# Dense feed-forward of the second block: Strassen's seven block products in place of eight

**Profiler page.** The page is one execution under the profiler, slowest core; times in us unless marked ns, Lnnn a source line. Parts: engine busy times, 40 slices in busy tenths (PEclk is TensorE's granted clock), DMA queues, the critical chain, the costliest instruction groups (busy, mean ns, idle before and its releaser), DMA issues.

```text
span 1832.3 us, 22707 instructions
## 1 busy us (share of the span) xinstructions
PE 1692.3 (92%) x9967; PEld 896.6 (49%) x9967; DVE 435.6 (24%) x778; ACT 192.0 (10%) x327; POOL 40.5 (2%) x126
## 2 busy tenths in 40 slices
PE   8989987777999999999998999999999999898778
PEld 6679564343764444547653444454444444332223
DVE  2776532111642000036350010010010002010013
ACT  2352121111121000010210000000000000000001
POOL 5002000000000000000000000000000000000000
PEclk9999999898999999999999999999999999999899
DMA  7032659999665332361558999999999999999990
GB/s 280 4 125 86 244 240 421 422 422 406 256 242 183 138 138 69 115 241 61 212 206 316 405 417 421 419 429 415 399 424 423 419 421 428 418 422 420 420 410 32
DMA packets 97999, 548.29 MB, mean 299 GB/s; under 512 B 7985, under 2 KB 13218, under 8 KB 76914
## 3 DMA queue, kind: packets, MB, share of 16 engines
q1 hardware_dynamic: 94768, 540.67, 73.2%
q0 software_dynamic: 1664, 5.05, 0.8%
q10 hardware_dynamic: 1474, 1.19, 0.2%
HBM read 543.51 MB, written 1.05 MB: 297 GB/s over the span
## 4 chain that ended last, share of the span: by engine, by line
PE 72%; DMA 18%; DVE 6%; ACT 1%; issue 1%; ACTq 0%; SPq 0%; DVEq 0%
PE ps L2070 22%; PE ps L2126 12%; DMA ring<-in_exp_w 8%; DMA ring<-in_w_down 7%; PE ps L1830 5%; PE ps L2005 4%; PE ps L1979 4%; PE ps L2020 4%; PE ps L1877 3%; PE ps L1769 2%; PE ps L1541 2%; DMA work<-in_exp_w 2%; PE ps L1949 2%; PE ps L1917 2%; PE ps L1660 2%
## 5 line engine op out<-in xcount | busy, mean ns | idle before, releaser
L2070 PE MATMUL ps<-ring,xT 128*64 128x448 f32 (+2 forms) x2336 | 481.4, 559 | 28.8 <-DMA ring<-in_exp_w 24.9
L2070 PEld LDWEIGHTS ps<-ring,xT 128*64 128x64 f32 (+2 forms) x2336 | 198.4, 140 | 289.8 <-issue 287.5
L2126 PE MATMUL ps<-ring,work 128*32 128x512 f32 (+2 forms) x966 | 224.5, 614 | 11.5 <-DMA ring<-in_exp_w 11.5
L2956 DVE TENSOR_TENSOR work<-work,ps 128x448 f32<-128x448 f32 x40 | 34.4, 921 | 499.5 <-PE ps L2070 499.5
L2126 PEld LDWEIGHTS ps<-ring,work 128*32 128x32 f32 (+2 forms) x966 | 79.2, 138 | 145.2 <-issue 145.2
L1830 PE MATMUL ps<-xT,ring 128*128 128x256 f32 x384 | 86.0, 388 | 0.0
L1830 PEld LDWEIGHTS ps<-xT,ring 128*128 128x128 f32 x384 | 74.7, 195 | 10.6
L1979 PE MATMUL ps<-ring,work 128*128 128x512 f32 x176 | 77.6, 593 | 0.6 <-DVE work L2866 0.6
L2005 PE MATMUL ps<-ring,xT 128*128 128x512 f32 (+1 forms) x192 | 77.6, 557 | 0.2 <-ACT xT L1189 0.2
L2020 PE MATMUL ps<-ring,xT 128*128 128x512 f32 (+1 forms) x192 | 77.6, 557 | 0.0
L1747 PE MATMUL ps<-ring,work 128*32 128x256 f32 x944 | 59.5, 405 | 19.1 <-DMA ring<-in_w_up 18.0
(11 more groups left out here) (512 smaller groups left out, 1500.7 us busy)
## 6 DMA issues: line engine op xcount, KB each, us to landing
ring<-in_exp_w SPq DMA_DIRECT2D x173, 1792.0 KB, 19.2
work<-in_exp_w SPq DMA_DIRECT2D x19, 1792.0 KB, 20.1
ring<-in_w_down SPq DMA_DIRECT2D x32, 1024.0 KB, 18.4
ring<-in_w_up SPq DMA_DIRECT2D x31, 1024.0 KB, 20.1
ring<-in_dense_w SPq DMA_DIRECT2D x15, 2048.0 KB, 8.0
ring<-in_w_gate SPq DMA_DIRECT2D x28, 1024.0 KB, 17.2
ring<-in_w_in SPq DMA_DIRECT2D x6, 2048.0 KB, 13.7
ring<-in_w_in SPq DMA_DIRECT2D x8, 1104.0 KB, 15.8
```

Of the source, the lines that this page charges most:

```text
L2070: ins = mm(ps[at:at + width, b, 0:RUN_BLOCK], run_x(r)[:, k, at:at + width], w[m][:, i, b * RUN_BLOCK:(b + 1) * RUN_BLOCK], start=(k == 0) ...
L2126: ins = mm(ps[at:at + width, bank + n, :], turned[:, c * P + at:c * P + at + width], w[m][:, i * 512:(i + 1) * 512], start=(u == 0 and c = ...
```

**Timings so far.**

- time, median of 3 runs: 1830.05 us (1829.69 to 1835.26)
- the profiled execution's own time: 1834.11 us
- its span in the profile: 1832.3 us
- TensorE busy over the span: 1692.3 us (92%)
- DVE busy: 435.6 us (24%)
- ScalarE busy: 192.0 us (10%)
- mean DMA rate: 299 GB/s

**Computes.**

```
D_FF_DENSE = 2816                      # D_MODEL = 1024, SEQ = 256
def swiglu(h, w1, w3, w2):
    return (jax.nn.silu(h @ w1) * (h @ w3)) @ w2
...
x = layer_norm(DEEPNORM_ALPHA * x + f, ln2_g[i], ln2_b[i])     # f = swiglu(x, ...)
x = x + jax.nn.sigmoid(x @ ple_gate_w[i]) * (p[i] @ ple_w[i])
```

**Modification.** The dense stage is done by Strassen's scheme in the form of Winograd. x, w1, w3, w2 and the hidden rows are each cut into two by two blocks; four sums of left blocks, four sums of weight blocks (T1 to T4 up, U1 to U4 down) and seven sums of products stand in place of the eighth product. The weight sums are made on DVE, mostly in place in the ring. The six hidden units become four of 512 and two of 384 columns, taken in pairs; the turned hidden rows of all units are kept, and the w2 products come after all w1 and w3 products.

```diff
+        s1_x, s2_x, s4_x = cut(work, 6656, 4, P), cut(work, 7168, 4, P), cut(xn_flat, 1536, 4, P)
+        s_w2 = [[cut(work, at, 2, P) for at in ats] for ats in ((7680, 3584, 3840), (6656, 6912, 7168))]
+        c1, u2, u4, sum_0, sum_1 = (cut(work, 4096 + 512 * i, 512) for i in range(5))
+        hT_low, hT_high = cut(work, 7992, 16, S), cut(xn_flat, 0, 6, S)
...
-        UD = [512] * (FD // 512) + [FD % 512]
+        UD = [512] * 4 + [384] * 2
+        UD_AT = [sum(UD[:u]) for u in range(len(UD))]
+        DOWN = [4] * 5 + [2]
...
-        DENSE = [(what, u) for u in range(len(UD)) for what in ("w1", "w3", "w2")]
+        DENSE = [(what, 2 * g + i) for g in range(len(UD) // 2) for what in ("w1", "w3") for i in range(2)]
+        DENSE += [("w2", j) for j in range(len(DOWN))]
...
+        def blocks_of(m):
+
+            f = UD[2 * (m // 2)]
+            even, odd = [chunked(place(n), f) for n in dense_matrix(m)]
+            return even[:, 0:4, :], odd[:, 0:4, :], even[:, 4:8, :], odd[:, 4:8, :]
...
+        def product(i):
+
+            return ps[:, {1: 2, 2: 3, 3: 6, 6: 0, 5: 1, 7: 5, 4: 4}[i], :]
...
-            for u in range(len(UD)):
-                for t in range(TT):
-                    act.wait_ge(*(bp(f"up {u}") if t == 0 else read_dense("w3", u)))
-                    if u > 0:
-                        act.wait_ge(*bd(f"hidden {u - 1} {t}"))
-                    ba.raise_by(act.activation(hs[:, t, 0:UD[u]], ps[:, t, 0:UD[u]], ACT.Silu), f"silu {u} {t}")
+            da, dd, dp = dn["act"], dn["dve"], dn["pe"]
+            for m in range(6):
+                g, f = m // 2, UD[2 * (m // 2)]
+                act.wait_ge(*dp(f"P1 {m}"))
+                if m > 0:
+                    act.wait_ge(*dd(f"u2 {m - 1}"))
+                da.raise_by(act.activation(c1[:, 0:f], product(1)[:, 0:f], ACT.Copy), f"c1 {m}")
+                for q in range(4) if m % 2 == 0 else ():
+                    act.wait_ge(*dd(f"{('C11', 'C21', 'C12', 'C22')[q]} {m}"))
+                    da.raise_by(act.activation(quarter_of(g, q), quarter_of(g, q), ACT.Silu), f"silu {g} {q}")
+            act.wait_ge(*bp("pT 0"))
+            ba.raise_by(act.activation(pT_last, ps[:, 7, :].rearrange("p (k t) -> p k t", k=2), ACT.Copy), "pT 0")
+            act.wait_ge(*dp("Q1 5"))
+            act.wait_ge(*dd("u2 5"))
+            da.raise_by(act.activation(c1, product(1), ACT.Copy), "c1 w2")
...
-            before_ = None
-            for u in range(len(UD)):
...
-                    for k in range(KD):
-                        if (u, k) == (0, 4):
-                            pe.wait_ge(*ba(f"xT ffn 0 {2 * t + 1}"))
-                        ins = mm(ps[:, t, 0:UD[u]], xT[:, k, t * P:(t + 1) * P], chunked(place(n1), UD[u])[:, k, :],
-                                 start=(k == 0), stop=(k == KD - 1))
...
+            def up_product(m, i, left, right):
+
+                f = UD[2 * (m // 2)]
+                for k in range(4):
+                    ins = mm(product(i)[:, 0:f], left[:, k, :], right[:, k, :], start=(k == 0), stop=(k == 3))
+                    if (i, k) == (5, 0):
+                        ins.then_inc(used, 2)
+                dp.raise_by(ins, f"P{i} {m}")
...
+            def turn_quarter(g, q):
+
+                t, u = q % 2, 2 * g + q // 2
+                pe.wait_ge(*dd(f"{('C11', 'C21', 'C12', 'C22')[q]} {2 * g + 1}"))
+                if (g, q) > (0, 0):
+                    pe.wait_ge(*dd(f"hT {g} {q - 1}" if q else f"hT {g - 1} 3"))
+                v = quarter_of(g, q)
+                for c in range(UD[u] // P):
+                    ins = turn_(ps[:, 7, c * P:(c + 1) * P], v[:, c * P:(c + 1) * P], ident[:, :])
+                dp.raise_by(ins, f"turn {g} {q}")
...
+            def up_matrix(m):
+
+                even, odd = dense_matrix(m)
+                b11, b12, b21, b22 = blocks_of(m)
+                a11, a12, a21, a22 = xT[:, 0:4, 0:P], xT[:, 4:8, 0:P], xT[:, 0:4, P:S], xT[:, 4:8, P:S]
+                turned = m in (2, 4)
+                has(even)
+                pe.wait_ge(*(da(f"c1 {m - 1}") if m else ba("xT ffn 0 0")))
+                up_product(m, 1, a11, b11)
+                if turned:
+                    turn_quarter(m // 2 - 1, 0)
+                pe.wait_ge(*(dd(f"C11 {m - 1}") if m else ba("xT ffn 0 1")))
+                up_product(m, 2, a12, b21)
+                if m == 0:
+                    turn_tile(x_sb, bp, "xT ffn 0", 1, [bd("ln1 0 1")], 4)
+                if turned:
+                    turn_quarter(m // 2 - 1, 1)
+                has(odd)
+                pe.wait_ge(*(dd(f"C12 {m - 1}") if m else dd("S4 x")))
+                up_product(m, 3, s4_x, b22)
+                if turned:
+                    turn_quarter(m // 2 - 1, 2)
+                pe.wait_ge(*(dd(f"C22 {m - 1}") if m else dd("S3 x")))
+                pe.wait_ge(*dd(f"T3 {m}"))
+                up_product(m, 7, a21, b12)
+                if turned:
+                    turn_quarter(m // 2 - 1, 3)
+                pe.wait_ge(*dd(f"T2 {m}"))
+                up_product(m, 6, s2_x, b22)
+                pe.wait_ge(*dd(f"T4 {m}"))
+                pe.wait_ge(*(dd(f"C21 {m - 1}") if m else ba("xT ffn 0 3")))
+                up_product(m, 4, a22, b21)
+                if m > 0:
+                    pe.wait_ge(*dd(f"u4 {m - 1}"))
+                up_product(m, 5, s1_x, t1_of(UD[2 * (m // 2)]))
+
+            def down_part(j):
+
+                n = DOWN[j] // 2
+                b11, b12, b21, b22 = down_blocks(j)
+                a11, a12, a21, a22 = hidden_blocks(j)
+                s1, s2, s4 = s_w2[j % 2]
+                t1, t2 = u_sums(n)
+                last = j == len(DOWN) - 1
+
+                def part(i, left, right):
+                    for k in range(n):
+                        ins = mm(product(i), left[:, k, :], right[:, k, :], start=(j == 0 and k == 0), stop=(last and k == n - 1))
+                    if last or i in (2, 5):
+                        dp.raise_by(ins, f"Q{i} {j}")
+                    elif i == 4:
                         ins.then_inc(used, 1)
+
+                def bank_read(name):
+                    if j == 0:
+                        pe.wait_ge(*name)
+
+                has(dense_at("w2", j))
+                bank_read(da("c1 5"))
+                part(1, a11, b11)
+                if j == 0:
+                    turn_quarter(2, 0)
+                if j == 1:
+                    pe.wait_ge(*dd("hT 2 3"))
+                    pe.wait_ge(ld_p, 16 * TT)
+                    for k in range(2):
+                        for i in range(TT):
+                            ins = turn_(ps[:, 7, k * S + i * P:k * S + (i + 1) * P], p_sb[i][:, k * P:(k + 1) * P], ident[:, :])
+                    bp.raise_by(ins, "pT 0")
+                bank_read(dd("C11 5"))
+                part(2, a12, b21)
+                pe.wait_ge(*dd(f"S w2 {j}"))
+                bank_read(dd("C12 5"))
+                part(3, s4, b22)
+                bank_read(dd("u2 5"))
+                pe.wait_ge(*dd(f"U2 {j}"))
+                part(6, s2, t2)
+                if j == 0:
+                    turn_quarter(2, 1)
+                bank_read(dd("u4 5"))
+                part(5, s1, t1)
+                if j == 0:
+                    turn_quarter(2, 2)
+                bank_read(dd("C22 5"))
+                pe.wait_ge(*dd(f"U3 {j}"))
+                part(7, a21, b12)
+                if j == 0:
+                    turn_quarter(2, 3)
+                bank_read(dd("C21 5"))
+                pe.wait_ge(*dd(f"U4 {j}"))
+                part(4, a22, b21)
...
+            def first_sums(m):
+
+                for n in dense_matrix(m):
+                    dve.wait_ge(*landed_by(n))
+                if m > 0:
+                    dve.wait_ge(*dp(f"P5 {m - 1}"))
+                b11, b12, b21, b22 = blocks_of(m)
+                mark(dd, tt(t1_of(UD[2 * (m // 2)]), b12, b11, ALU.subtract), f"T1 {m}")
+
+            def third_sums(m):
+
+                b11, b12, b21, b22 = blocks_of(m)
+                mark(dd, tt(b12, b22, b12, ALU.subtract), f"T3 {m}")
...
+                if l == 0:
+                    first_sums(0)
+                    third_sums(0)
...
+            def hidden_copy(g, q):
+
+                t, u = q % 2, 2 * g + q // 2
+                dve.wait_ge(*dp(f"turn {g} {q}"))
+                n = UD[u] // P
+                mark(dd, cp(hT_of(UD_AT[u] // P, n)[:, :, t * P:(t + 1) * P], ps[:, 7, 0:UD[u]].rearrange("p (c s) -> p c s", c=n)),
+                     f"hT {g} {q}")
+
+            def combine(m, q, left, i, op, name):
+
+                g, f = m // 2, UD[2 * (m // 2)]
+                to = quarter_of(g, q)
+                if m % 2 == 0:
+                    if g > 0:
+                        dve.wait_ge(*dp(f"turn {g - 1} {q}"))
+                    mark(dd, tt(to, left[:, 0:f], product(i)[:, 0:f], op), f"{name} {m}")
+                else:
```

(217 more changed lines are left out.)

**Effect.** Faster: a run takes 1.1% less time than it did.

| | before | after |
|---|---|---|
| time, median (lowest to highest) | 1831.84 us (1829.69 to 1835.26) | 1812.54 us (1810.97 to 1814.8) |
| the profiled execution's span | 1832.3 us | 1812.9 us |
| dense stage, first up product to first gate product | 559.22 to 802.42: 243.20 us | 561.02 to 786.09: 225.07 us |
| gate products to first expert product | 802.42 to 946.40: 143.98 us | 786.09 to 928.43: 142.34 us |

The ratio of the times is 0.9886, 95% interval 0.9867 to 0.9906: 19.3 us faster between the medians. The stage itself is 18.1 us shorter. Stretches outside the stage differ by some microseconds from execution to execution: in the five traces of kernels with the change, which are alike ahead of the stage, it starts at 555.35 to 561.02 us.

A forecast was written before the change was run, and what follows sets the result against it. The prediction took TensorE to bound the dense stage: 28.3 us saved on products, less 3.5 us of exposed waits, plus 1 us from an earlier layer norm, net 26 us, giving 1804 us with a range of 1798 to 1815 us.

The forecast's parts named there:

- the term for exposed waits: Dense stage: some 3 us at the start plus perhaps 0.5 us at the switch to down products, 3.5 us in all.
- Seven eighths of 227 us of products, 28.3 us saved: Dense stage on TensorE: 264 products' worth at 0.86 us take 227 us; seven eighths are 198 us, saving 28.3 us.
- The sums hide under TensorE: Up matrices: the added DVE sums and copies run beside 24 us of TensorE work per matrix, without lengthening the stage.
- the strongest way to a slower kernel: Six up matrices: weight sums 2.5 times as long (5.7 us each) open 51 us of waits, ending near 1855 us; slower: 0.05.
- The 14 to 20 us of DVE work in an up matrix: DVE work added per up matrix: four block sums, seven PSUM sums, and in every second matrix four products and four copies.
- The tightest spot: Between up matrices: first and third weight sum end about 8 us behind the last product, covered by three products (10.3 us).
- Some 3 us at the start for the sums of x, 0.5 us at the switch to the down products: Dense stage: x sums wait for both turned row tiles, some 3 us exposed; perhaps 0.5 us more at the down switch.
- The layer norm starts about 1 us earlier after the last product: End of the dense stage: the layer norm begins about 1 us earlier after the last product, a gain of 1 us.
- The tail moves forward whole: Behind the dense stage: expert-weight waits begin at 974 us, behind the router, so the whole tail moves forward.

**Why the prediction was right, and 8.5 us too low.**

The kernel became faster because its dense stage, which TensorE bounds, makes seven block products where it made eight: the stage fell from 243.20 to 225.07 us, the kernel from 1831.84 to 1812.54 us. The forecast was 1804 us with a range of 1798 to 1815; side and mechanism held. What failed was the term for exposed waits: 3.5 us were put down, and 11.0 us were measured, with what the clock took behind them.

Of the 8.5 us by which the time was missed, 1.8 us are the base: the forecast was counted from 1830.05 us, the median of three executions, and with a fourth it is 1831.84. The change itself was forecast at 26 us and measured at 19.3 in the whole time and 18.1 in the stage. The range held because it allowed a gain as small as 15 us.

- *Seven eighths of 227 us of products, 28.3 us saved.* Right. A product of four steps on 512 columns takes 3.43 us from start to start, before and after, also while DVE rewrites the weights beside it. Putting an eighth product back into each of the six up matrices (x @ w1 or x @ w3 for one pair of hidden units; 18.9 us in all) made the stage 12.8 us longer and the kernel 15.0 us slower; the 6 us that did not show in the stage filled waits that the change had opened. The other things that the change does to the stage, new unit sizes and the w2 products moved to the end, cannot be the cause: TensorE was idle for only 1.9 us of the old stage.
- *The sums hide under TensorE.* Right in load: DVE works 143.95 of the stage's 225.07 us, with 2.29 us for a sum of 2048 elements and 0.69 us for a PSUM sum, just what the forecast had taken from the trace before. So the strongest way to a slower kernel, weight sums of 2.5 times the length, did not come about. (The 14 to 20 us of DVE work in an up matrix were counted high: the four products fall in the second, fourth and sixth matrix, the four copies in the third and fifth.)
- *The tightest spot is the first and third weight sum, with three products to cover it, so nothing is exposed in steady state.* This is the step that failed. The products that need these sums never waited. But in the third and fifth up matrix the copy of the first turned quarter of hidden rows stood behind the two sums in DVE's program, and the next turn, which needs the same PSUM bank, had only one product behind the first turn to cover it. TensorE waited 1.91 and 2.54 us. The forecast had counted the copies in DVE's load and had not asked who waits for each. Its own figures would have given most of the first wait: the sums end 8 us behind the last product and the copy 0.7 us later, while product, turn and product take 3.43 + 0.44 + 3.43 = 7.3 us, an estimate of 1.4 us. The second wait is longer because there the products are on 384 columns (2.58 us), while the sums that close the matrix before are still on 512. With that one copy ahead of the sums, the waits fell from 4.5 to 0.3 us, the stage became 5.8 us shorter, and the kernel took 1809.25 us.
- *Some 3 us at the start for the sums of x, 0.5 us at the switch to the down products.* Right: 3.11 and 0.20 us.
- *No term for the clock behind a wait.* Missing. Behind the wait of 3.11 us the granted clock was 0.62 and then 0.77 until 578 us, and the product there took 5.21 in place of 3.43 us; behind the wait of 2.54 us it was 0.50 from 676 to 678 us, TensorE's lower level of 1.2 GHz, and a turn and a product took 4.50 in place of 3.02 us. Together 3.3 us. With 28 turns of the identity matrix put into the first wait the clock stayed at 1.00 and the product took 3.51 us. The Trainium skill ("TensorE: Matmul & The Clock Gate", Part 1) says that the array's default state is the throttled one and that activity releases it; the trace agrees in so far as the lower level shows behind these two waits, and behind the one of 1.91 us it shows no loss (granted clock 1.00 from 624 to 630 us).
- *The layer norm starts about 1 us earlier after the last product.* Right in size: its statistics begin 1.3 us after the last down product (777.61 to 778.90) where it was 2.6 us (793.17 to 795.78). From the end of that product to the first gate product it took 9.25 us before (793.17 to 802.42) and 8.48 us after (777.61 to 786.09); TensorE no longer waits for the norm there (0.60 us before).
- *The tail moves forward whole.* Right: the waits for expert weights began at 956.49 in place of 974.47 us.

The sum with the measured terms is 28.3 - 3.3 (start and switch) - 4.5 (turns) - 3.3 (clock) + 0.8 (gate) = 18.0 us; the stage became 18.1 us shorter. A wait of 0.58 us in front of the last down product of the kernel before, which went as well, is not in this sum, so it closes to about half a microsecond and not to 0.1.

With the copy moved and the first wait filled, the stage was 25.7 us shorter than before the change, where 26 had been forecast, and the kernel took 1807.75 us: 23.7 us less than the 1831.40 us of the kernel before beside it, and 3.8 us above the forecast of 1804. Between 1.4 and 1.8 us of that is the base; the rest is not traced to one place, and is no more than the unchanged stretches vary between executions (from the gate products to the experts 146.88 us in one, 142.34 us in another).

**What to carry to other kernels.**

Count a new helper's load first, and then, for each of its short operations, ask which instruction of the bounding engine waits for it and what stands ahead of it in the helper's own program: here DVE had a third of the stage free, and a copy of 0.69 us behind two long sums still cost 1.9 us in one place and 4.0 us in the other, 1.5 of them by the clock. Let an operation that frees a buffer go ahead of long ones that nobody needs yet. A forecast for a stage that TensorE fills should price a new wait by its length and by what the clock takes behind it, by rows of the same kernel at the lower level.

**What the runs showed that was not expected.**

Two waits of similar length were followed by different clocks: after 1.91 us idle the granted clock was 1.00, the next turn took 0.63 us and the product behind it 3.43 us, as elsewhere, while after 2.54 us idle the granted clock was 0.50 and a turn and a product lost 1.5 us. The run with only the first wait filled shows the same pair again: no loss behind 1.91 us (turn and product 3.90 us, 617.09 to 620.99), 1.7 us lost behind 2.55 us. With turns of the identity matrix in the longest wait, whose results nobody uses, the clock stayed at 1.00 through it. What decides between the two cases is not tested here.

DVE's sums in place in the weight ring and TensorE's products did not slow each other: 2292 ns for a sum of 2048 elements and 3.43 us for a product of four steps, each as in the kernel before, where DVE made no sums in the ring.
